# Up projections of two MLPs by seven products in place of eight, with three split products in one PSUM bank

**Trace summary.** The page is one execution under the profiler, slowest core; times in us unless marked ns, Lnnn a source line. Parts: engine busy times, 40 slices in busy tenths (PEclk is TensorE's granted clock), DMA queues, the critical chain, the costliest instruction groups (busy, mean ns, idle before and its releaser), DMA issues. The chain is left out here.

```text
span 2965.2 us, 51232 instructions
## 1 busy us (share of the span) xinstructions
PE 2851.3 (96%) x21758; PEld 2709.3 (91%) x21758; DVE 1339.4 (45%) x1746; ACT 517.6 (17%) x827; POOL 721.5 (24%) x437
## 2 busy tenths in 40 slices
PE   6999999999999999999998999899999999999997
PEld 6989898889999999999988898766899999999997
DVE  6665555646422332323546666355454223332233
ACT  3222222212000000000213444333210000000001
POOL 2100000013333333333321110112233333333331
PEclk8999999999999999999999999999999999999998
DMA  4111111211111111111211001466111111111111
GB/s 110 52 53 53 53 53 53 93 33 50 44 49 45 43 50 44 43 50 43 55 38 28 30 28 34 178 262 246 41 44 43 44 50 43 49 45 43 47 47 72
DMA packets 211773, 183.92 MB, mean 62 GB/s; under 512 B 21777, under 2 KB 199745, under 8 KB 209505
## 3 DMA queue, kind: packets, MB, share of 16 engines
q1 hardware_dynamic: 176192, 123.58, 13.8%
q0 software_dynamic: 4608, 41.95, 3.6%
q10 hardware_dynamic: 30752, 14.99, 1.9%
HBM read 162.79 MB, written 17.71 MB: 61 GB/s over the span
## 5 line engine op out<-in xcount | busy, mean ns | idle before, releaser
L156 POOL CAST w_hi<-w_raw 128x1024 fp32r<-128x1024 f32 (+2 forms) x148 | 143.0, 967 | 1194.7 <-PEq L1227 975.7
L158 POOL TENSOR_TENSOR w_lo<-w_raw,w_hi 128x1024 fp32r<-128x1024 f32 (+2 forms) x148 | 396.7, 2681 | 11.9
L1425 DVE TENSOR_TENSOR h<-h,G 128x1050 f32<-128x1050 f32 x120 | 149.7, 1247 | 482.6 <-PE G L217 482.6
L217 PE MATMUL G<-a_lo,w_hi 128*128 128x350 f32 x1536 | 330.8, 323 | 0.0
L217 PE MATMUL G<-a_hi,w_hi 128*128 128x350 f32 x1536 | 330.6, 323 | 0.0
L217 PE MATMUL G<-a_hi,w_lo 128*128 128x350 f32 x1536 | 330.2, 323 | 0.0
L1356 ACT ACTIVATE a_hi<-ua 128x1050 fp32r<-128x1050 f32 x64 | 69.4, 1084 | 1219.9 <-DVE ua L1415 1219.9
L217 PEld LDWEIGHTS G<-a_lo,w_hi 128*128 128x128 f32 x1536 | 262.7, 189 | 0.0
L1412 DVE TENSOR_TENSOR ua<-G,rstd 128x1050 f32<-128x1050 f32 x64 | 80.1, 1252 | 402.3 <-PE G L217 402.2
L217 PEld LDWEIGHTS G<-a_hi,w_hi 128*128 128x128 f32 x1536 | 261.5, 189 | 0.0
L217 PEld LDWEIGHTS G<-a_hi,w_lo 128*128 128x128 f32 x1536 | 260.9, 189 | 0.0
(11 more groups left out here) (390 smaller groups left out, 4685.7 us busy)
## 6 DMA issues: line engine op xcount, KB each, us to landing
w_raw<-in_w_up SPq DMA_DIRECT2D x64, 512.0 KB, 4.2
w_raw<-in_w_down SPq DMA_DIRECT2D x64, 512.0 KB, 3.4
w_raw<-in_hg_wq SPq DMA_DIRECT2D x8, 512.0 KB, 3.8
w_raw<-in_hg_wf SPq DMA_DIRECT2D x8, 512.0 KB, 3.8
w_raw<-in_hg_wi SPq DMA_DIRECT2D x8, 512.0 KB, 3.9
w_raw<-in_hg_wg SPq DMA_DIRECT2D x8, 512.0 KB, 4.2
s_old<-in_state_hgrn ACTq DMA_DIRECT2D x8, 512.0 KB, 5.5
out_state_hgrn_sample<-s_new ACTq DMA_DIRECT2D x8, 512.0 KB, 3.7
```

The source lines that it names most:

```text
L156: nc.gpsimd.tensor_copy(high, raw).then_inc(k.w_hi_done, 1)
L158: nc.gpsimd.tensor_tensor(low, raw, high, ALU.subtract).then_inc(k.w_split, 1)
L217: last = nc.tensor.matmul(out, w(a, t), x(b, t, c), start=(t == 0 and (a, b) == ORDER[0]), stop=(t == nk - 1 and (a, b) == ORDER[-1]))
L1425: nc.vector.tensor_tensor(h, h, tile(k, (g0 + 1 + t) % 2), ALU.add).then_inc(k.g_free, 1)
```

**Timings so far.**

| | us |
|---|---|
| median of 3 runs | 2968.97 |
| lowest, highest | 2967.33, 2970.69 |
| span of the profiled execution | 2965.2 |
| MLP of layer 0, from its first matmul to its last | 717.4 to 1463.9 |
| MLP of layer 1, from its first matmul to its last | 2189.8 to 2937.6 |
| TensorE busy | 2851.3 |
| VectorE busy | 1339.4 |
| ScalarE busy | 517.6 |
| GpSimd busy | 721.5 |

**Computes.**

```python
def rmsnorm(x, g):
    y = xf * lax.rsqrt(jnp.mean(xf * xf, axis=-1, keepdims=True) + EPS)
    return (y * g.astype(jnp.float32)).astype(x.dtype)
def sq_relu_mlp(x, w_up, w_down):
    h = jax.nn.relu(x @ w_up)
    return (h * h) @ w_down
h = h + sq_relu_mlp(rmsnorm(h, p["norm_mlp"][layer]), p["w_up"][layer], p["w_down"][layer])
```

**Modification.** The tokens (1048 columns without the padding) are cut in two halves of 524, the hidden tiles are taken in 16 pairs, and the 8 input tiles in 4 even and 4 odd ones. That makes a product of 2 x 2 blocks, which Strassen's scheme (in Winograd's form) makes from seven block products, P1 to P7, in place of eight. Their operands are sums: of weights S1 to S4 (made by DVE for each pair), of activations T1 to T4 (made by DVE once, at the start). All are split in high and low parts: the high parts by ACT, the low parts of activations by DVE, those of weights by POOL.

- A product runs over 4 input tiles, then over two quarters of the tokens (262 columns, each in a bank of its own), then over the three split products. So three matmuls in a row go to the same bank.
- Sums of products are made in PSUM where they can: P1, P6, P7 and P4 of a pair go to the same two banks (`a0` or `a1`), P5 and P3 to two others (`c`), P2 to `M` (`b`). ACT copies the values in between to SBUF (E1, E2, E3), DVE adds them (`take`), scales with 1/rms and applies the ReLU, ACT squares, SP stores the result in DRAM (`kept_a`).
- SBUF is short: the weights of odd pairs lie in the room of `h`, which is copied to DRAM (`kept_h`) ahead of it and back at the end of the up part.
- The up part is complete before the down part starts. The down part has the same products as before, and its activations come from DRAM, a group at a time, ACT and DVE splitting them again.
- Semaphores of stages that are over are freed, and POOL clears them once between two stages.

The diff, cut to its core:

```diff
--- before.py
+++ after.py
...
-W_GROUP, G_GROUP = 8, 12
+W_GROUP, G_GROUP = 4, 8
+HALF = PROMPT // 2 + DEC // 2
+QUARTER = HALF // 2
+PAIRS = D_FF // (2 * P)
+KH = KD // 2
+OP_BYTES = KH * HALF * 4
...
+OPERANDS = {"P1": ("A11", "B11"), "P2": ("A12", "B21"), "P3": ("S4", "B22"), "P4": ("A22", "T4"),
+            "P5": ("S1", "T1"), "P6": ("S2", "T2"), "P7": ("S3", "T3")}
+WEIGHTS = ("A11", "A12", "S2", "S1", "S3", "A22", "S4")
+SUMS = ("S1", "S2", "S3", "S4")
+FIRST_X, LATER_X = ("B11", "B21", "T2", "T1"), ("T3", "T4", "B22")
+LAST_WEIGHT_AT = ("A11", "A12", "S2", "S1", "S3", "A22", "S4")
...
+def product_order():
+
+    out = []
+    for i in range(PAIRS + 1):
+        for e, lag in (("P1", 0), ("P4", 1), ("P2", 0), ("P3", 1), ("P6", 0), ("P5", 0), ("P7", 0)):
+            if 0 <= i - lag < PAIRS:
+                out.append((e, i - lag))
+    return out
+
+
+PRODUCT = counted(*product_order())
...
+        sp.wait_ge(k.w_split, w0 - 2 + 3)
+        for x in ("A11", "A21", "A22", "A12"):
+            self.load_raw(sp, x, 0)
+        for t in range(KD - 1):
+            final(t)
+            sp.dma_start(k.kept_h[t], k.h[:, t, :]).then_inc(self.h_kept, 16)
+        sp.wait_ge(self.h_kept, self.at("h_kept", 16 * (KD - 1)))
...
+        sp.wait_ge(self.x_high, self.at("x_high", HIGH_X["Y2", KH - 1]))
+        sp.wait_ge(self.x_exact, self.at("x_exact", EXACT_X["T4", KH - 1]))
+        self.raw_used(sp, 0)
+        for x in ("A11", "A21", "A22", "A12"):
+            self.load_raw(sp, x, 1)
+        self.store(sp, "C11", 0)
+        for i in range(1, PAIRS):
+            if i + 1 < PAIRS:
+                sp.wait_ge(self.up_done, self.at("up_done", PRODUCT["P7", i - 1]))
+                self.raw_used(sp, i)
+                for x in ("A11", "A21", "A12"):
+                    self.load_raw(sp, x, i + 1)
+                sp.wait_ge(self.up_done, self.at("up_done", PRODUCT["P4", i - 1]))
+                self.load_raw(sp, "A22", i + 1)
+            self.store(sp, "C22", i - 1)
...
+        for p in range(PAIRS):
+            for x in WEIGHTS:
+                pool.wait_ge(self.w_high, self.at("w_high", WEIGHT[x, p]))
+                pool.wait_ge(self.summed, self.at("summed", SUM["S3" if x == "A11" else "S4", p]))
+                nc.gpsimd.tensor_tensor(self.w_lo[p % 2][x][:, :, :], self.w_raw[p % 2][x][:, :, :],
+                                        self.w_hi[p % 2][x][:, :, :], ALU.subtract).then_inc(self.w_ready, 1)
         split_blocks(k, pool, W_GROUP * GROUPS, n0=self.w0)
...
+        act.wait_ge(k.w_split, self.w0 + 2)
+        weight("S1", 0)
+        early("E1", "P1", 0)
+        high("T3", 0)
+        high("T3", 1)
+        weight("S3", 0)
+        high("T3", 2)
+        high("T3", 3)
+        act.wait_ge(self.norm_done, self.at("norm_done", 1))
+        for c, slot in enumerate(("c", "a1")):
+            nc.scalar.activation(self.sq[:, c, :].rearrange("p (c n) -> p c n", c=2), self.both(slot), ACT.Sqrt,
+                                 bias=k.eps[:, 0:1], scale=1.0 / D).then_inc(self.rooted, 1)
+        early("E2", "P6", 0)
+        for j in range(KH):
+            high("T4", j)
+        weight("A22", 0)
+        weight("S4", 0)
+        for j in range(KH):
+            nc.scalar.activation(self.op_hi["B22"][:, j, :], self.op_raw["B22"][:, j, :],
+                                 copy).then_inc(self.x_high, 1)
+        square("C11", 0)
+        weight("A11", 1)
+        weight("A12", 1)
...
+        for i in range(1, PAIRS):
+            if i > 1:
+                early("E3", "P7", i - 1)
+                if i + 1 < PAIRS:
+                    weight("A11", i + 1)
+            early("E1", "P1", i)
+            square("C22", i - 1)
+            if i == 1:
+                weight("A11", i + 1)
+            if i + 1 < PAIRS:
+                weight("A12", i + 1)
+            square("C21", i - 1)
+            square("C11", i)
+            if i + 1 < PAIRS:
+                weight("S2", i + 1)
+                weight("S1", i + 1)
+            square("C12", i - 1)
+            early("E2", "P6", i)
+            if i + 1 < PAIRS:
...
+        def product(x, p, slot, first=False):
+            a, b = OPERANDS[x]
+            pe.wait_ge(self.w_ready, self.at("w_ready", WEIGHT[a, p]))
+            w = {"hi": self.w_hi[p % 2][a], "lo": self.w_lo[p % 2][a]}
+            moving = {"hi": self.op_hi[b], "lo": self.op_lo[b]}
+            for j in range(KH):
+                if p == 0:
+                    pe.wait_ge(self.x_low, self.at("x_low", LOW_X[b, j]))
+                for c in range(2):
+                    for u, v in ORDER:
+                        last = nc.tensor.matmul(self.bank(slot, c), w[u][:, j, :],
+                                                moving[v][:, j, c * QUARTER:(c + 1) * QUARTER],
+                                                start=(first and j == 0 and (u, v) == ORDER[0]),
+                                                stop=(j == KH - 1 and (u, v) == ORDER[-1]),
...
+        pe.wait_ge(k.g_free, g0 - 1)
+        for b in range(2):
+            pe.wait_ge(k.m_free[b], k.m_read[b])
+        product("P1", 0, "a0", True)
+        product("P2", 0, "b", True)
+        pe.wait_ge(k.g_free, g0)
+        norm()
+        for i in range(PAIRS):
+            if i > 0:
+                if i == 1:
+                    pe.wait_ge(self.rooted, self.at("rooted", 2))
+                else:
+                    pe.wait_ge(self.quarter, self.at("quarter", QUARTERS["C21", i - 2]))
+                product("P1", i, f"a{i % 2}", True)
+                pe.wait_ge(self.early_out, self.at("early_out", EARLY_OUT["E3", i - 1]))
+                product("P4", i - 1, f"a{(i - 1) % 2}")
+                pe.wait_ge(self.taken, self.at("taken", TAKEN["C11", i - 1]))
+                product("P2", i, "b", True)
+                pe.wait_ge(self.taken, self.at("taken", TAKEN["C22", i - 1]))
+                product("P3", i - 1, "c")
+            pe.wait_ge(self.early_out, self.at("early_out", EARLY_OUT["E1", i]))
+            product("P6", i, f"a{i % 2}")
+            if i > 0:
+                pe.wait_ge(self.taken, self.at("taken", TAKEN["C12", i - 1]))
+            else:
+                pe.wait_ge(self.rooted, self.at("rooted", 2))
+            product("P5", i, "c", True)
...
+        if t % 2 == 0:
+            dve.wait_ge(self.x_high, self.at("x_high", HIGH_X["B11", j]))
+            nc.vector.scalar_tensor_tensor(out=self.op_lo["B11"][:, j, :], in0=self.side(t, 0), scalar=g,
+                                           in1=self.op_hi["B11"][:, j, :], op0=ALU.mult,
+                                           op1=ALU.subtract).then_inc(self.x_low, 1)
+            dve.wait_ge(self.x_high, self.at("x_high", HIGH_X["Y1", j]))
+            raw = self.op_raw["T1"][:, j, :]
+            nc.vector.scalar_tensor_tensor(out=raw, in0=self.side(t, 1), scalar=g, in1=raw, op0=ALU.mult,
+                                           op1=ALU.subtract).then_inc(self.x_exact, 1)
+        else:
+            dve.wait_ge(k.g_free, added)
+            dve.wait_ge(self.x_exact, self.at("x_exact", EXACT_X["T1", j]))
+            nc.vector.scalar_tensor_tensor(out=self.op_raw["T2"][:, j, :], in0=self.side(t, 1), scalar=g,
+                                           in1=self.op_raw["T1"][:, j, :], op0=ALU.mult,
+                                           op1=ALU.subtract).then_inc(self.x_exact, 1)
+            dve.wait_ge(self.x_high, self.at("x_high", HIGH_X["B21", j]))
+            nc.vector.scalar_tensor_tensor(out=self.op_lo["B21"][:, j, :], in0=self.side(t, 0), scalar=g,
+                                           in1=self.op_hi["B21"][:, j, :], op0=ALU.mult,
+                                           op1=ALU.subtract).then_inc(self.x_low, 1)
+            for x in ("T2", "T1"):
+                self.low_x(dve, x, j)
+        for c in range(2):
...
+    def sum_weights(self, dve, x, p):
+
+        raw = self.w_raw[p % 2]
+        arrives = {"S1": ("A21", "A22"), "S2": ("A11",), "S3": (), "S4": ("A12",)}[x]
...
+        if p > 1 and x == "S4":
+            dve.wait_ge(self.up_done, self.at("up_done", PRODUCT["P3", p - 2]))
+        if x in ("S2", "S4"):
+            dve.wait_ge(self.summed, self.at("summed", SUM[{"S2": "S1", "S4": "S2"}[x], p]))
+        out, a, b, op = {"S1": ("S1", "S3", "A22", ALU.add), "S2": ("S2", "S1", "A11", ALU.subtract),
+                         "S3": ("S3", "S3", "A11", ALU.subtract), "S4": ("S4", "A12", "S2", ALU.subtract)}[x]
+        self.k.nc.vector.tensor_tensor(raw[out][:, :, :], raw[a][:, :, :], raw[b][:, :, :],
+                                       op).then_inc(self.summed, 1)
 
...
+            if n > RINGS:
+                dve.wait_ge(self.a_stored[(n - 1) % RINGS], self.at("a_stored", 16 * ((n - 1) // RINGS)))
+            if x == "C21":
+                dve.wait_ge(self.up_done, self.at("up_done", PRODUCT["P4", p]))
+                scale(ring, self.both(f"a{p % 2}"), c).then_inc(self.quarter, 1)
```

(81 more changed lines are left out.)

495 lines of the change are left out of this document (363 added, 132 removed).

**After the run.** Run time went down by 1.6%.

| | before | after |
|---|---|---|
| median (us) | 2969.52 | 2921.84 |
| lowest, highest of four runs | 2967.33, 2970.69 | 2918.42, 2922.01 |
| span of the profiled execution | 2965.2 | 2919.9 |
| MLP of layer 0, from the projection's last matmul to the last down matmul | 747.8 | 733.1 |
| MLP of layer 1, the same | 749.1 | 720.1 |

The change makes the kernel faster by 1.6%: the ratio of the times is 0.9842, 95% interval 0.9828 to 0.9856. The forecast was 2934 us, 12 us too high, with the right sign and inside the range. Of the 12 us, 10.7 are in the span of the profiled execution; the rest is that the median lies 1.9 us above that span, where the forecast took 3.8. Behind the numbers of the table stand the same two places of the program in both kernels, so each stretch holds the whole start of an MLP, and the stretches can be subtracted.

What follows compares the result with a forecast made beforehand. TensorE's matmul count times start spacing was taken to bound each MLP. From 2965.2 us: 88.6 less for columns, 50 more for starts, 3 for up-part ends, 1 for semaphores; with 3.8 to the median, 2934 us, range 2900 to 2982.

Steps and rivals of the forecast that it cites:

- E3: Not a run: ACT's copy out of PSUM, forecast to be held up at the up part's end, 1.5 us a layer.
- half clock: Behind the pause at each MLP's start, matmuls run at 1.2 GHz: 2.4 us lost for each layer.
- stops at the starts: PE waiting at each MLP's start: net 17.8 us in layer 1, 27.5 us in layer 0, before the slower clock.
- Columns: Up projection: 2688 matmuls of 262 columns at 121.7 ns replace 2304 at 161.2 ns, gaining 88.6 us in all.
- The bank: Matmuls of the up products: changing the PSUM bank or staying in it was costed at nothing either way.
- The loop's waits: Steady loop over pairs: PE waits costed at nothing, with 1.6 us to spare before P5 needs C12's banks.
- The chain from the last addition: Serial work, mainly DVE's, before P1 of pair 1: 34 us, of it some 4 us for sharing with POOL.
- layer 0 is worse: Layer 0's start: DVE's last residual addition ends at 726, not 717.3, so 8.7 us more are lost there.
- list of signs: What the changed profile should show, including layer 0's last residual addition some 9 us behind the projection's last matmul.
- The end of the up part: ACT's high parts of the first down group delay its copy: 1.5 us a layer lost, between 0 and 5.
- issue: Idle time in the MLP stretch of the kernel before, 1.8 us, subtracted before computing the 161.2 ns matmul spacing.
- clearing of semaphores: POOL clearing semaphores between two stages: 1 us added, with no trace row behind it.

Runs made afterwards that it cites:

- bank_each: The changed kernel with two inner loops of a product swapped, so the PSUM bank changes at every matmul: 2922.07 us, ratio to before 0.9849.
- a22_late: The changed kernel with SP issuing the load of weights A22 one product (2.9 us) later, when P2 is done: 2938.38 us.
- pool_light: The changed kernel with pair 0's low weights set to zero by POOL instead of computed by subtraction: 2913.17 us.

**Why the prediction was right, and where it was off.**

By distances of starts in the two MLP stretches (a distance over 0.3 us is a stop, all others are PE moving):

| two layers, us | forecast | measured |
|---|---|---|
| PE moving, half clock included | -88.6 + 4.8 = -83.8 | 1487.7 to 1406.0, -81.7 |
| stops at the starts | 50.1 - 4.8 = +45.3 | +40.9 |
| stops at the ends of the up parts | +3.0 | +2.0 |
| stops inside the loop of before | none | -5.0 |
| two MLPs | -35.5 | -43.8 |
| all other stretches | +1.0 | -1.4 |
| span | -34.5 | -45.2 |

**Columns.** Forecast 121.7 ns. From the second product of pair 1 to the last start of pair 15 it is (1073.35 - 768.49) us/2495 = 122.2 ns in layer 0 and (2513.75 - 2209.80) us/2495 = 121.8 ns in layer 1. The line through the earlier trace rows was good to 0.1 to 0.5 ns, which is 1.6 us in all. The first row also holds a piece at the half clock that the forecast left out, shown below (20 starts at 218.5 ns in place of 122, 1.9 us), and 0.6 us less of it than forecast behind the second pauses (4.2 for 4.8). That is 0.9 us more than the row's difference of 2.1, and stays open. The gap rule that the prediction took from the Trainium skill ("TensorE: Matmul & The Clock Gate", Back-to-back issue gap) gives 111.7 ns at 262 columns, as an estimate, 10 ns short of the trace.

**The bank.** Right at nothing: bank_each differs from after by 0.5 us in the two MLPs.

**The loop's waits.** Right at nothing: no stop in 15 pairs. In the pair below P6 starts at 1003.14 (the first matmul of T behind those of B), so P5 starts 24 matmuls later, at 1006.1, and C12's banks are read by 1003.85 + 0.69 = 1004.5: 1.5 us to spare, where the forecast had 1.6. PE first, then DVE:

```profile
1003.02 0.28 PE L1725 MATMUL G<-B_hi,wS_hi 128*128 128x262 f32 x1
1003.14 0.28 PE L1725 MATMUL G<-T_lo,wS_hi 128*128 128x262 f32 x1
```

```profile
1001.85 2.08 DVE L1861 TENSOR_TENSOR wS_raw<-wS_raw,wA_raw 128x512 f32<-128x512 f32 x3
1003.85 0.69 DVE L1887 TENSOR_TENSOR ring<-G,E 128x524 f32<-128x524 f32 x1
```

In a22_late DVE is 1.8 us late and PE idle for 0.3 us, which is that difference.

**The start.** The chain from the last addition was forecast to the microsecond in layer 0 (34.0, of it 3.9 for POOL) and 1.8 us too long in layer 1 (32.2, of it 2.1 for POOL). That layer 0 is worse was right too: its last addition ends at 729.1, 10.3 us behind the projection's last matmul, where the sum had 726 and the list of signs "some 9" (the projection itself ends 2.8 us later than before, at 718.8). What wasn't seen: P1 of pair 0, which the forecast let run right behind the projection, started only at 729.3. The profile puts this wait down to the addition, but by the code P1 needs only the addition before it, which ended at 720.55; what came last is the low part of A11, which POOL makes only when DVE has made the sum S3, and which is done at 729.07. In pool_light P1 of pair 0 starts at 725.14, ahead of the end of the last addition at 726.00.

```profile
725.26 2.08 DVE L1861 TENSOR_TENSOR wS_raw<-wS_raw,wA_raw 128x512 f32<-128x512 f32 x3
...
727.49 2.82 POOL L1573 TENSOR_TENSOR wA_lo<-wA_raw,wA_hi 128x512 fp32r<-128x512 f32 x2 [28.33 <-ACT wS_hi L1606]
```

It cost nothing on the path, since pair 0's work only fills the time ahead of pair 1; but it made a second pause, and behind it a piece at the half clock, a third beside those of pair 1 in the two layers:

```profile
729.30:733.30 4.00, 3.97 (x18) 4.00 (x19) 4.00 (x4) 2.97 (x6) 2.71 (x2) 0.50 0.00 0
```

That, too, lies ahead of a pause that DVE's chain ends, and DVE has no idle time in it. The 4.4 us that the starts came out cheaper are 1.8 from layer 1's sharing and 1.5 from stops of before at its own starts (1.71 and 0.43 us between starts, in each layer; the forecast took off 1.4); the remaining 1.1 us isn't accounted for.

**The end of the up part.** 0.98 us a layer in place of 1.5. The place, ACT's copy E3, was right; the reason wasn't, and that the number came near is luck. PE, then ACT:

```profile
1074.33 0.39 PE L1725 MATMUL G<-T_lo,wA_hi 128*128 128x262 f32 x1 [0.70 <-ACT E L1614]
```

```profile
1068.28 3.98 ACT L1625 ACTIVATE a_hi<-a_raw 128x1048 fp32r<-128x1048 f32 x4
1073.67 0.61 ACT L1614 ACTIVATE E<-G 128x524 f32<-128x524 f32 x1 [1.42 <-PE G L1725]
```

The forecast had the high parts of the first down group hold up E3. They are done at 1072.26, and ACT then stands still for 1.42 us until P7 ends. PE waits for the copy itself: in the loop P1 of the next pair (2.9 us) runs beside E3, and behind the last pair there is none.

**The step that failed** was a term left out, and it is the largest part of the error. The prediction read 4 us of idle time in the whole MLP of before and put 1.8 us of "issue" away as a constant. It wasn't: in each layer PE stops twice in the middle of the stretch, as in the kernel before at

```profile
952.25 0.75 PE L217 MATMUL G<-xg_lo_a,w_hi 128*128 128x350 f32 x3 [0.71 <-issue]
```

and again 186.8 us later, at 1139.06 (layer 1: 2424.99 and 187.1 us on). The distances of starts there are 1.04, 1.37, 1.23 and 1.37 us. 186.8 us is one pass of PE's loop over two groups: 1152 matmuls at 161.2 ns are 185.7, and the second stop adds 1.2. The loop has three passes, and the two stops lie where the first and the second end and the loop jumps back; where the third ends, at 1324.7, there is none. The kernel after has no such stop: its up part isn't a loop on PE, and in the down part, whose loop has 576 matmuls a pass, no distance is over 0.17 us. That the length of a pass is what makes the stop was argued from these places; it wasn't tried.

**The rest.** The stretches that the change doesn't touch came out 1.4 us shorter, where 1 us more was forecast for the clearing of semaphores. This can't be put down to the change: the same code between the two MLPs took 724.5 us before, 719.7 after and up to 725.3 in the experiments. Ahead of the first MLP it was 2.8 us more after, behind the second 0.5 us more. What moves these stretches stays open, and the 1 us for the semaphores can't be seen beside it.

**What to carry to other kernels.**

Cost a matmul from two rows of the same kind and interpolate, and look for the floor of short matmuls (111 to 112 ns here) before cutting the moving operand finer; the two orders of banks tried here cost the same. Check a forecast that came near for its reason too: the stop at the end of the up part had another. This scheme, which saves products, paid with a serial start: count that chain operation by operation on the engine that makes the operands, add the time that it shares with GpSimd, and put what the next stage waits for first in each queue (5 us a layer here). And list the stops of the old code that go with it: idle time called "issue" wasn't a constant here.
